# First stage of a streaming encoder step: x loaded and scaled first, modulation and projections pair by pair

**Trace summary.** How to read it: one execution, slowest core, us unless ns; L and a number is a source line. 1 busy time by engine, 2 the same in 40 slices (tenths; PEclk the granted TensorE clock), 3 DMA queues, 4 the chain that set the end, 5 groups by cost and what they waited for, 6 DMA issues and landing times.

```text
span 1102.0 us, 15924 instructions
## 1 busy us (share of the span) xinstructions
PE 1015.3 (92%) x5658; PEld 903.1 (82%) x5658; DVE 819.0 (74%) x1463; ACT 504.6 (46%) x845; POOL 382.0 (35%) x247
## 2 busy tenths in 40 slices
PE   5989898899999999999999996888899689999995
PEld 3679766799989999999999996666777578888873
DVE  1577699999998989999999995666676426543345
ACT  4433365422123577777775334767767424111111
POOL 0222365412111355554547472234332323222120
PEclk9989899999999999999999998999999899999998
DMA  9612001123233222222222621343332327232221
GB/s 298 203 43 68 20 1 41 40 79 111 87 99 104 62 70 76 82 82 82 71 67 81 198 85 63 97 109 98 96 97 68 102 61 239 72 118 88 77 68 57
DMA packets 128277, 100.74 MB, mean 91 GB/s; under 512 B 12176, under 2 KB 119200, under 8 KB 128224
## 3 DMA queue, kind: packets, MB, share of 16 engines
q1 hardware_dynamic: 128224, 100.04, 30.9%
HBM read 74.04 MB, written 25.99 MB: 91 GB/s over the span
## 4 chain that ended last, share of the span: by engine, by line
PE 52%; DVE 23%; issue 15%; ACT 5%; DMA 2%; SPq 1%; POOL 1%; DVEq 1%; ACTq 0%
PE ps L579 15%; PE ps L580 15%; PE ps L581 15%; DVE scores L2042 6%; DVE best L2038 5%; PE ps L1754 2%; DVE hidden L2086 2%; DVE conv L2064 2%; DVE scores L2002 2%; PE ps L1484 2%; PE ps L1469 1%; DMA q_raw<-q_scratch 1%; DVE mult L2081 1%; DVE pt_lo L2203 1%; DMA x_in<-in_x_prompt 1%
## 5 line engine op out<-in xcount | busy, mean ns | idle before, releaser
L579 PE MATMUL ps<-h_hi,w_hi 128*128 128x364 f32 (+1 forms) x984 | 327.1, 332 | 4.8 <-DVE h_lo L1940 4.1
L580 PE MATMUL ps<-h_lo,w_hi 128*128 128x364 f32 (+1 forms) x984 | 325.7, 331 | 0.0
L581 PE MATMUL ps<-h_hi,w_lo 128*128 128x364 f32 (+1 forms) x984 | 325.3, 331 | 0.0
L898 POOL TENSOR_TENSOR w_lo<-w_raw,w_hi 128x1024 fp32r<-128x1024 f32 (+1 forms) x41 | 102.0, 2489 | 316.8 <-ACT w_hi L1091 234.6
L579 PEld LDWEIGHTS ps<-h_hi,w_hi 128*128 128x128 f32 (+1 forms) x984 | 185.9, 189 | 6.5 <-issue 4.2
L580 PEld LDWEIGHTS ps<-h_lo,w_hi 128*128 128x128 f32 (+1 forms) x984 | 186.1, 189 | 1.5
L581 PEld LDWEIGHTS ps<-h_hi,w_lo 128*128 128x128 f32 (+1 forms) x984 | 185.6, 189 | 0.7
L2042 DVE MATCH_REPLACE8 scores<-best,scores 128x512 f32<-128x512 f32 (+6 forms) x204 | 172.3, 856 | 0.0
L2038 DVE MAX8 best<-scores 128x8 f32<-128x512 f32 (+6 forms) x204 | 162.9, 860 | 1.8
L1106 ACT ACTIVATE stage<-ps 128x364 f32<-128x364 f32 (+1 forms) x66 | 29.6, 473 | 142.3 <-PE ps L581 134.4
L1010 POOL TENSOR_TENSOR y_lo<-y_raw,y_hi 128x1024 fp32r<-128x1024 f32 (+1 forms) x18 | 42.7, 2371 | 124.7 <-ACT y_hi L1363 124.7
(11 more groups left out here) (251 smaller groups left out, 2013.3 us busy)
## 6 DMA issues: line engine op xcount, KB each, us to landing
w_raw<-in_w_in SPq DMA_DIRECT2D x40, 512.0 KB, 4.7
w_mod_raw<-in_w_mod SPq DMA_DIRECT2D x8, 1024.0 KB, 12.1
y_raw<-y_scratch SPq DMA_DIRECT2D x16, 512.0 KB, 4.3
wo_raw<-in_w_out SPq DMA_DIRECT2D x10, 512.0 KB, 5.1
q_scratch<-stage SPq DMA_DIRECT2D x8, 546.0 KB, 3.7
y_scratch<-y_a SPq DMA_DIRECT2D x8, 546.0 KB, 3.6
zb_scratch<-stage SPq DMA_DIRECT2D x8, 546.0 KB, 4.5
x_in<-in_x_prompt SPq DMA_DIRECT2D x8, 512.0 KB, 8.1
```

The costliest lines, as they stand in the source:

```text
L579: nc.tensor.matmul(out, w_part_hi, x_hi, start=first, stop=False)
L580: nc.tensor.matmul(out, w_part_hi, x_lo, start=False, stop=False)
L581: return nc.tensor.matmul(out, w_part_lo, x_hi, start=False, stop=last)
L898: pool.tensor_tensor(w_lo[:, slot, :, 0:width], w_raw[:, slot, :, 0:width], f32(w_hi[:, slot, :, 0:width]), ALU.subtract).then_inc(w_lo_do ...
```

**Starting point.**

- median of 3 runs: 1106.31 us
- the profiled execution's own time: 1103.76 us
- its span: 1102.0 us
- granted TensorE clock, mean: 0.975
- TensorE busy: 1015.3 us (92%)
- VectorE busy: 819.0 us (74%)
- ScalarE busy: 504.6 us (46%)
- chain that ended last: PE 52%, DVE 23%, issue 15%

**Task.**

```python
def rms_norm(x, g):
    xf = x.astype(jnp.float32)
    y = xf * lax.rsqrt(jnp.mean(xf * xf, axis=-1, keepdims=True) + EPS)
    return (y * g.astype(jnp.float32)).astype(x.dtype)

mod = jax.nn.silu(c) @ w_mod + b_mod
shift, scale, gate = jnp.split(mod, 3, axis=-1)
hn = rms_norm(x, g_norm) * (1.0 + scale[:, None]) + shift[:, None]
u = hn @ w_in
...  # conv and RG-LRU on one part of u, top-k sparse attention on the other
y = jnp.concatenate([ya, yb], axis=-1) @ w_out
x_out = x + gate[:, None] * y
```

**Patch.** x is loaded ahead of w_mod. The squares of tiles 1, 3, 5 and 7 go from ScalarE to VectorE; VectorE scales x in place by 1/rms, and the turn is a plain transpose. w_mod comes as four pairs of blocks, for each 256 columns of scale and 256 of shift. TensorE computes shift with w_mod stationary, so that the result is already a column for each partition; the scale of pairs 0 to 2 is summed on VectorE and reduced over partitions by matmuls with ones, and pair 3's scale is done like shift. ScalarE modulates (Identity with scale and bias) and rounds; VectorE does all of h_lo; TensorE projects blocks k of a pair as it comes, with the shift and scale work of later pairs between them.

```diff
-            load_mod(0)
-            load_mod(1)
+            def load_pair(m):
+                sp.dma_start(w_scale[m][:, :, :], w_mod[:, :, D + MOD_CH * m:D + MOD_CH * (m + 1)]).then_inc(scale_in[m], 16)
+                sp.dma_start(w_shift[m][:, :, :], w_mod[:, :, MOD_CH * m:MOD_CH * (m + 1)]).then_inc(shift_in[m], 16)
+
+            for i in range(NT):
+                n = tile_at(i)[1]
+                sp.dma_start(x_in[0:n, i, :], row_slice(x_rows, i)).then_inc(x_in_s[i], 16)
+            load_pair(0)
...
             load_w(0, IK, 72)
+            load_w(J_IQ, IQ)
+            for m in range(1, MOD_PAIRS):
+                load_pair(m)
...
# ScalarE
+            act.wait_ge(xt_read, NT)
+            for k in range(KT):
+                if k % 2 == 0:
+                    act.wait_ge(mod_step, k + 2)
+                for b, cols in ((0, slice(0, S0)), (1, slice(S0, TP))):
+                    nc.scalar.activation(x_t[:, k, cols], x_t[:, k, cols], ACT.Identity, bias=mod[:, k, b:b + 1],
+                                         scale=shiftscale[:, k, b:b + 1]).then_inc(h_full, 1)
+                act.wait_ge(h_full, 2 * k + 2)
+                nc.scalar.activation(h_hi[:, k, :], x_t[:, k, :], ACT.Copy).then_inc(h_hi_done, 1)
...
# TensorE
+            def shift_part(m):
+
+                pe.wait_ge(shift_in[m], 16)
+                if m == 1:
+                    pe.wait_ge(vec_done, 1)
+                if m >= 2:
+                    pe.wait_ge(mod_step, 2 * m - 3)
+                for j in range(2 * m, 2 * m + 2):
+                    cols = slice(P * (j - 2 * m), P * (j - 2 * m + 1))
+                    for k in range(KT):
+                        nc.tensor.matmul(ps[:, 6 + m % 2, 2 * j:2 * j + 2], w_shift[m][:, k, cols], silc[:, k, :],
                                          start=(k == 0), stop=(k == KT - 1))
...
+            def scale_sums(m):
+
+                pe.wait_ge(mod_acc_step, 16 * (m + 1))
+                for j in range(2 * m, 2 * m + 2):
+                    cols = slice(P * (j - 2 * m), P * (j - 2 * m + 1))
+                    for b in range(2):
+                        c = 16 + 2 * j + b
+                        x = nc.tensor.matmul(ps[:, 6 + m % 2, c:c + 1], mod_acc[:, m, b, cols], ones[:, 0:1], start=True, stop=True)
+                x.then_inc(mod_ready, 1)
...
-                    x = nc.tensor.matmul(ps[:, b, P * (k % 4):P * (k % 4) + n], x_in[0:n, i, P * k:P * (k + 1)],
-                                         x_diags[0:n, i, 0:n], start=True, stop=True)
+                    x = nc.tensor.transpose(ps[:, b, P * (k % 4):P * (k % 4) + n], x_in[0:n, i, P * k:P * (k + 1)],
+                                            ident[0:n, 0:n])
...
+            for i in range(NT):
+                turn_x(i)
+            shift_part(0)
...
+            scale_sums(0)
+            shift_part(1)
...
             for k in range(KT):
...
+                if k == 1:
+                    scale_sums(1)
+                    shift_part(2)
+                    shift_part(3)
+                if k == 3:
+                    scale_sums(2)
+                    scale_part(3)
...
# VectorE
+            def add_scale(m, ks):
+
+                dve.wait_ge(scale_in[m], 16)
+                for k in ks:
+                    for b in range(2):
+                        out, w = mod_acc[:, m, b, :], w_scale[m][:, k, :]
+                        if k == 0:
+                            x = V.tensor_scalar(out, w, silc[:, k, b:b + 1], None, ALU.mult)
+                        else:
+                            dve.wait_ge(mod_acc_step, 16 * m + 2 * k + b - 1)
+                            x = V.scalar_tensor_tensor(out, w, silc[:, k, b:b + 1], out, ALU.mult, ALU.add)
+                        x.then_inc(mod_acc_step, 1)
...
+            def scale_x(i):
+                n = tile_at(i)[1]
+                V.tensor_scalar(x_in[0:n, i, :], x_in[0:n, i, :], rstd[0:n, 0, i:i + 1], None, ALU.mult).then_inc(x_scaled, 1)
...
+            add_scale(0, range(KT))
...
+            for m in range(MOD_PAIRS):
+                take_mod(m)
+                if m + 1 < SUMMED_PAIRS:
+                    add_scale(m + 1, range(0, KT // 2))
+                h_low(2 * m)
+                h_low(2 * m + 1)
+                if m + 1 < SUMMED_PAIRS:
+                    add_scale(m + 1, range(KT // 2, KT))
```

More of the change, by code:

```diff
@@ L230, in turn_bank_user_before @@
     return TURN_BANK_USERS[r - 2] if r >= 2 else None
[L233 to L237, removed]
+MOD_PAIRS = 4
+MOD_CH = D // MOD_PAIRS
 EARLY_TILES = (0, 1, 2, 3)
+VECTOR_SQUARES = (1, 3, 5, 7)
+SUMMED_PAIRS = 3
 LATE_TILES = (4, 5, 6, 7, 8)
-POOL_LOW = (2, 5)
 SHARED_ROUNDS = TOPK_S // 8
@@ L319, in build @@
     z = Zone(zone_scores)
[L320 to L323, removed]
+    mod_acc = z.take("mod_acc", [P, MOD_PAIRS, 2, MOD_CH], F32)
+    w_shift = [at(f"w_shift{m}", [P, KT, MOD_CH], F32, zone_h + nbytes([P, 2, TP], F32) * m) for m in range(MOD_PAIRS)]
+    w_scale = [at(f"w_scale{m}", [P, KT, MOD_CH], F32, zone_h + nbytes([P, KT + 2 * m, TP], F32)) for m in range(MOD_PAIRS)]
     zone_w = zh.end
@@ L451, in build @@
     x_in_s = [sem(f"x_in{i}") for i in range(NT)]
-    wmod_in = [sem(f"wmod_in{i}") for i in range(MOD_CHUNKS)]
+    shift_in = [sem(f"shift_in{i}") for i in range(MOD_PAIRS)]
+    scale_in = [sem(f"scale_in{i}") for i in range(MOD_PAIRS)]
     w_landed = [sem(f"w_landed{i}") for i in range(2)]
@@ L464, in build @@
     sq_done = sem("sq_done")
+    sq_vector = sem("sq_vector")
     rs_step = sem("rs_step")
     rs_sqrt = sem("rs_sqrt")
-    x_diag = sem("x_diag")
-    mod_chunk = sem("mod_chunk")
-    mod_rows_done = sem("mod_rows_done")
+    x_scaled = sem("x_scaled")
     mod_acc_step = sem("mod_acc_step")
@@ L477, in build @@
     h_lo_done = sem("h_lo_done")
-    h_lo_pool = sem("h_lo_pool")
     soft_act = sem("soft_act")
@@ L602, in _ @@
             sp.dma_start(craw[:, 1, :], a["c_sample"].rearrange("b (p k) -> p (b k)", k=KT)).then_inc(c_in, 16)
-            def load_mod(m):
-                cols = slice(MOD_CH * m, MOD_CH * (m + 1))
-                sp.dma_start(w_mod_raw[:, :, cols], w_mod[:, :, cols]).then_inc(wmod_in[m], 16)
-            load_mod(0)
-            load_mod(1)
+            def load_pair(m):
[5 more added lines that the diff above has]
+            load_pair(0)
             rows(V_SHIFT, 24, a["b_mod"].rearrange("l (r c) -> (l r) c", c=P))
@@ L619, in _ @@
             rows(0, 24, a["state_conv"].rearrange("l b j (r c) -> (l b j r) c", c=P), 1)
[L620 to L626, removed]
             load_w(0, IK, 72)
+            load_w(J_IQ, IQ)
+            for m in range(1, MOD_PAIRS):
+                load_pair(m)
             for m in range(4):
[L629 to L633, removed]
+                if m > 0:
+                    load_w(J_IQ + m, IQ + P * m)
+                else:
+                    sp.wait_ge(h_lo_done, KT)
                     sp.dma_start(cache_ik[:, :, :], a["cache_idx_k"].rearrange(
@@ L902, in _ @@
             split_w(1, 1)
-            for k in POOL_LOW:
-                pool.wait_ge(h_hi_done, k + 1)
-                pool.tensor_tensor(h_lo[:, k, :], x_t[:, k, :], f32(h_hi[:, k, :]), ALU.subtract).then_inc(h_lo_pool, 1)
             for j in range(2, J_Q + 2):
@@ L1050, in square_x @@
                 if i >= 2:
-                    act.wait_ge(sq_done, i - 1)
-                nc.scalar.activation(stage[0:n, i % 2, 0:D], x_in[0:n, i, :], ACT.Square,
+                    act.wait_ge(sq_done, i // 2)
+                nc.scalar.activation(stage[0:n, 0, 0:D], x_in[0:n, i, :], ACT.Square,
                                      accum_out=ssq[0:n, 0, i:i + 1]).then_inc(sq_done, 1)
@@ L1067, in read_turned @@
                                      ACT.Copy).then_inc(xt_read, 1)
-            for i in EARLY_TILES:
-                square_x(i)
+            square_x(0)
+            square_x(2)
             root(0, P, slice(0, len(EARLY_TILES)))
             square_x(4)
-            for i in range(4):
-                square_x(5 + i)
-                read_turned(i)
+            square_x(6)
+            read_turned(0)
+            square_x(8)
+            read_turned(1)
             root(1, P, slice(len(EARLY_TILES), NT))
[L1078 to L1082, removed]
+            for i in range(2, NT):
                 read_turned(i)
@@ L1094, in _ @@
             split_w(1, 1)
+            act.wait_ge(xt_read, NT)
             for k in range(KT):
+                if k % 2 == 0:
[3 more added lines that the diff above has]
+                                         scale=shiftscale[:, k, b:b + 1]).then_inc(h_full, 1)
                 act.wait_ge(h_full, 2 * k + 2)
                 nc.scalar.activation(h_hi[:, k, :], x_t[:, k, :], ACT.Copy).then_inc(h_hi_done, 1)
+            act.wait_ge(vec_done, 1)
+            nc.scalar.activation(soft[:, 0, :], vec[:, V_LAM:V_LAM + 8], ACT.Abs).then_inc(soft_act, 1)
+            act.wait_ge(soft_act, 1)
```

(120 more changed lines are left out.)

**After the run.** Run time went up by 0.58%.

| | before | after |
|---|---|---|
| median of 20 runs, us | 1103.91 (1099.78 to 1108.33) | 1110.74 (1105.23 to 1113.87) |
| the profiled execution, us | 1103.76 | 1107.55 |
| its span, us | 1102.0 | 1105.8 |
| its mean granted TensorE clock | 0.975 | 0.959 |

The kernel became slower: the ratio to the kernel before is 1.0058, 95% interval 1.0044 to 1.0072. The two profiles differ by 3.8 us, since the profiled run after is one of the quick ones of its twenty; where the rest of the 6.8 us between the medians lies is not shown. In the profiles the difference arises wholly ahead of 130 us: ScalarE reads the first index scores at 125.50 us before and at 129.47 us after, and behind that the distance stays at 3 to 4 us.

The account below looks back on a forecast made before the run. The order of first-stage work was taken as the bound: projections start near 36 us, some 24 us earlier, part given back to 14 us of TensorE work and waits, leaving 10 us gained. Forecast 1096 us, range 1089 to 1103.

Parts of the forecast that it names:

- 3 times 3.9 plus 2, or 14 us: TensorE work between the first projections: shift parts 2 and 3, scale part 3 and two sums, put at 14 us.
- the microsecond allowed for waits: First stage: TensorE was to wait about a microsecond for the later pairs of w_mod.
- the forecast 75 us: End of the first two sets of projections, forecast near 75 us instead of 85.3, 10 us gained.
- strongest way to end slower: Thin two-column matmuls and waits lower TensorE's clock; 144 projections cost 19 us more, about 1115 us; slower in all 0.07.
- All kept: Behind the first stage: the whole 10 us gain stays, since what follows waits for semaphores and not for a clock.
- forecast near 36 us: Start of the first projection on TensorE, near 36 us, some 24 us earlier than 60.02 us.
- x, its squares and turns: Start of the first stage: x lands near 14 us; squares, roots, scalings and turns end near 25 us.
- the first scale sum: VectorE's sum of the first scale pair: 16 steps on 256 columns, 6 us, ending near 29 us.
- the forecast's 3.9 us: TensorE's next shift part ahead of the first projection: 32 passes, 3.9 us.
- VectorE's low part: VectorE's step ahead of the first projection, taking the low part, put at 1.3 us.
- ScalarE's rounding: ScalarE ahead of the first projection: modulates and rounds in two passes of 1.1 us.

**Why the prediction was wrong.**

**Main cause.** The forecast was 10 us faster; the kernel became 0.58% slower, some 6 us, because the new shift and scale matmuls, which hold a 128x128 block of w_mod and stream two columns through it, let TensorE's clock fall to 1.2 GHz, and the projections behind them start at that clock. With the same matmuls streaming 128 columns (the two columns of silu(c) read 64 times over, the ones of the sums as well), in the same order and with the same waits, the kernel took 1102.71 us, 0.998 of the time before in place of 1.0058, and with the third load of w_in, the next weights, moved forward as well 1096.10 us, 0.9923.

**The step that failed** is the price of a thin pass: "3 times 3.9 plus 2, or 14 us" for the work between the projections, from 0.12 us a pass. It was read off a block of 16 passes in the kernel before, 1.95 us long, which stood directly behind wide matmuls at a clock of 1.00 and was over before the clock fell (56 to 58 us). In the changed kernel the clock fell within the new blocks of 64 and 32 passes: 0.19 us a pass for the 64. From the last projection ahead to the first behind, these blocks and the sums with them took 13.1 us (46.90 to 60.01) and 6.2 us (67.32 to 73.54), or 19.3 us in place of 14. Behind each of three blocks the next nine projections came 0.30 us apart in place of 0.17, 1.3 us each time. That is 9 us together, nearly the whole of the expected gain. With a start that was 3.6 us late, and less the microsecond allowed for waits, which did not occur, it is the way from the forecast 75 us for the end of the first two sets to the measured 86.89.

**The rival was named and given too small a chance.** The prediction's strongest way to end slower was this drop, with all 144 projections at the lower clock and 1115 us, and all ways to end slower had a chance of 0.07. The mechanism was right; the rows show that only 27 of the projections ran slow, and that the thin blocks themselves lost more. The warning was in the profile: between 56 and 60 us of the kernel before, where TensorE was idle, the clock had fallen, and the first nine projections paid for it.

```profile
54.00:56.00 2.00, 1.88 (x22) 1.00 0.00 0
56.00:58.00 2.00, 0.00 (x0) 0.56 0.00 0
58.00:60.00 2.00, 0.00 (x0) 0.50 0.00 0
60.00:62.00 2.00, 1.99 (x7) 0.50 0.00 0
```

It was at 0.50 by 56.4 us already, half a microsecond behind the last of 28 passes of one or two columns that stood ahead of the idle time. They may have had a part in this fall too; no run separates the two.

The Trainium skill, "TensorE: Matmul & The Clock Gate", section "HAM oscillation — how this bites in real kernels", gives as its rule that TensorE must not idle for long. This trace differs: from 48 to 60 us TensorE was never idle, and from 50 us on it was at 0.50; the measurement decides.

**"All kept" failed too.** The prediction held that an earlier end of the first stage would be kept in full, since what follows waits for semaphores. It does wait for them, but for one that the change moved. The third load of w_in stands in the queue behind a wait for the last h_lo. Before, h_lo was complete 8.6 us ahead of the end of the first two sets of projections, so the load was hidden; after, 4.5 us ahead, and ScalarE waited 0.90 us for it. The next projections started 3.63 us behind the transposes in place of 2.60, again at half clock (0.54 in 90 to 92 us). From the transposes to the first index scores it was 42.58 us in place of 40.17, so the late load cost 2.4 us. With that load moved ahead of the wait, alone, it was 40.17 again and the kernel took 1106.44 us, ratio 1.0018 (0.999 to 1.0046). Where the 128 columns made the stage shorter, this wait grew: TensorE sat idle from 81.6 to 84.1 us and then ran six microseconds at 0.50. The 128 columns and the earlier load together gain 1.3% on the changed kernel (0.9923 over 1.0058).

**The start was 3.6 us late.** The first projection was forecast near 36 us and came at 39.63. x, its squares and turns ended where they were put, near 25 us, and the first scale sum near 29. But the second pair's shift columns landed at 32.8 us, which the sum had left out, and their 32 passes then took 6.99 us at 0.50. At the forecast's 3.9 us they would have ended near 36.7, so most of the delay is again the clock, which had fallen behind the first thin block. The landing has its part: with 128 columns and the earlier load the first projection still comes only at 38.50 us, since TensorE there waits 2.74 us for these columns and the clock falls behind that wait (0.55 from 34 to 36 us).

**What held.** VectorE's low part took 1.29 us, ScalarE's rounding 1.11, and at the full clock projections came 0.17 us apart. Without the two causes the kernel takes 1096.10 us. That this is the forecast time to the microsecond is in part luck: it is 8.5 us below the time before of its own runs (1104.60), where 10 below 1106.31 was forecast, and its first two sets end at 77.22 us, not 75. Of the twenty runs of the changed kernel, which lie between 1105 and 1114 us, the slower tend to show the lower mean clock (0.955 to 0.965); what sets them apart is not shown.

**What to carry to other kernels.**

Price a matmul by its rate at the clock that it will leave behind, not by a short block that ran at the clock of its neighbours: the long runs of two-column matmuls cost twice here, in themselves and in the projections behind them, with TensorE busy all the while. Where the weight block must be loaded anyway, more columns were free here (0.12 us a pass with 128 columns at the full clock) and kept the clock up. When a stage is made shorter, look at which loads are queued behind its end: time that hid a transfer may be the time that was saved.

**What the runs showed of the hardware.**

TensorE was busy throughout and its clock fell all the same: 64 passes of two columns had TensorE at a busy share of 100% while the clock fell from 1.00 to 0.50, 64 passes of 128 columns in the same place ran at 1.00, in 7.36 us in place of 12.45. The busy share does not tell the two kinds apart: at the full clock a pass took 0.12 us with two columns (32 in 3.73 us) as with 128, and the weight loads (PEld) were busy 10.00 of 10.00 us from 50 to 60 us with two columns and 2.00 of 2.00 us from 48 to 50 us with 128. The same two-column form in groups of 16 passes with projections between them, later in the same kernel, showed no drop: the first group took 1.84 us, and the windows of the changed kernel from 360 to 600 us show

```profile
360.00:600.00 240.00, 240.00 (x1481) 238.81 (x1480) 226.95 (x402) 169.24 (x229) 121.08 (x56) 1.00 0.26 75
```

with the clock, third from the end, at 1.00 throughout.
